# Feature preparation in two passes, alternating 64-row products, and shared sample tiles in one Trainium2 inference kernel

### What does this kernel compute?

```python
kk = k * k_k
kk = kk / jnp.maximum(jnp.sqrt(jnp.sum(kk * kk, axis=-1, keepdims=True)), 1e-12)   # over the 64 of a head
k = k * (1.0 + (iclr - 1.0) * k_a)
...
def step(S, inp):
    r_t, d_t, k_t, v_t, kk_t, a_t = inp
    sa = jnp.einsum('bhvk,bhk->bhv', S, -kk_t)
    S = S * d_t[:, :, None, :] + sa[..., None] * (kk_t * a_t)[:, :, None, :] + v_t[..., None] * k_t[:, :, None, :]
    return S, jnp.einsum('bhvk,bhk->bhv', S, r_t)
```

```python
q = (xb @ w_q).reshape(blk, PEER_HEADS, 2, PEER_HALF)          # 8 heads, 2 x 128
s = jnp.einsum('thcd,hcnd->thcn', q, sub_keys)                  # 128 keys each
s_top, i_top = lax.top_k(s, PEER_TOPK)                          # 16
cand_s = (s_top[:, :, 0, :, None] + s_top[:, :, 1, None, :]).reshape(blk, PEER_HEADS, -1)
best_s, best_pos = lax.top_k(cand_s, PEER_TOPK)
gate = jax.nn.softmax(best_s, axis=-1)
```

### What does the change do?

- Features: a first pass over the columns makes keys, squares, decays and all features but without the norm. The norms of all 16 heads are gathered in 16 rows of one tile, get one square root and one reciprocal, and are spread back over the channels by a product; a second pass multiplies two features by them. The decay's scale moves into the exponentials, the squares to ScalarE, and two multiplications of the pooled part change places. The load of `reset` moves into the phase.
- Chunks and samples: products of 64 rows are issued in turns, one from the lower and one from the upper half of the partitions.
- Selection: heads are taken in the order 0, 4, 1, 5, 2, 6, 3, 7. At an even position only the four prompt tiles are handled; at an odd one the fifth tile holds the sample tokens of both heads of the pair. The first scores come ahead of the second queries. The two copies in the hybrid phase go.

```diff
+ORDER = [0, 4, 1, 5, 2, 6, 3, 7]
+PACK = len(TILES) - 1
+def tiles_in(j):
+    return PACK + j % 2
...
                     if h:
                         pe.wait_ge(s_done, h)
-                    for i, (t0, m) in enumerate(TILES):
+                    parts = [(i, 0, P, h) for i in range(PACK)]
+                    if h % 2:
+                        parts += [(PACK, 0, NS, h - 1), (PACK, NS, NS, h)]
+                    for i, p0, m, j in parts:
+                        t0 = TILES[i][0]
                         for c in range(2):
-                            last = pe.matmul(sc[0:m, i, c, :], qT[:, h % 2, c, t0:t0 + m], keysT[:, 2 * h + c, :],
-                                             start=True, stop=True)
+                            last = pe.matmul(sc[p0:p0 + m, i, c, :], qT[:, j % 4, c, t0:t0 + m],
+                                             keysT[:, 2 * ORDER[j] + c, :], start=True, stop=True)
                     last.then_inc(sc_done, 1)
-                for h in range(PH):
+                queries(0)
+                keys()
+                scores(0)
+                for h in range(1, PH):
                     queries(h)
-                    if h:
+                    if h > 1:
                         scores(h - 1)
-                    else:
-                        keys()
                 scores(PH - 1)
...
                 for h in range(PH):
+                    nt = tiles_in(h)
+                    tiles = [(i, c) for i in range(nt) for c in range(2)]
```

Every VectorE, ScalarE and GpSimd operation of the selection takes `0:nt` tiles instead of all `n`. In the hybrid phase:

```diff
-                sp.dma_start(idx[NS:P, PACK, 0:NPAIR // 2], idx[0:NS, PACK, NPAIR // 2:NPAIR]).then_inc(pair_in, 16)
-                sp.dma_start(sel[NS:P, PACK, 2, 0:PH // 2, :], sel[0:NS, PACK, 2, PH // 2:PH, :]).then_inc(pair_in, 16)
```

The features, VectorE:

```diff
-                    own(dve.tensor_scalar(kk[:, a, :], kh[:, c, :], vecT[:, c, R_KK:R_KK + 1], None, ALU.mult))
-                    dve.tensor_tensor(sq[:, a, :], kk[:, a, :], kk[:, a, :], ALU.mult).then_inc(sq_done, 1)
-                    own(dve.tensor_scalar(lw[:, a, :], cT[:, c, :], DECAY_SCALE, None, ALU.mult))
-                    own(dve.tensor_tensor_scan(c0[:, a, :], reset, lw[:, a, :], 0.0, ALU.mult, ALU.add))
+                    own(dve.tensor_tensor_scan(c0[:, a, :], reset, cT[:, c, :], 0.0, ALU.mult, ALU.add))
...
-                    dve.wait_ge(rt_done, c + 1)
-                    own(dve.tensor_scalar(nr[:, a, :], nr[:, a, :], 1e-12, None, ALU.max))
-                    dve.reciprocal(nr[:, a, :], nr[:, a, :]).then_inc(nr_done, 1)
                     if c:
-                        last_steps(c - 1)
-                last_steps(KD - 1)
+                        last_step(c - 1)
+                last_step(KD - 1)
+                dve.wait_ge(rt_done, 1)
+                own(dve.tensor_scalar(nr[:, :], nr[:, :], 1e-12, None, ALU.max))
+                dve.reciprocal(nr[:, :], nr[:, :]).then_inc(nr_done, 1)
...
+                for c in range(KD):
+                    dve.wait_ge(s_mm, c + 1)
+                    scale = acc[:, c % 2, :, 0:HALF]
+                    dve.tensor_tensor(halves(AR[:, c, 0, :]), halves(AR[:, c, 0, :]), scale, ALU.mult)
+                    dve.wait_ge(b_done, c + 1)
+                    dve.tensor_tensor(halves(bh[:, c, :]), halves(bh[:, c, :]), scale, ALU.mult).then_inc(s_done, 1)
```

ScalarE now makes `kh`, `kk` and the squares from the key product, and GpSimd multiplies `bh`, `kh` and `AR[:, c, 1, :]`, and `bh` once more by `kk`. TensorE sums the squares of a column into 16 rows and spreads the reciprocals back:

```diff
-                        last = pe.matmul(pn[:, h, 0:HALF], hb, sq[:, a, h * HALF:(h + 1) * HALF], start=True, stop=True)
+                        last = pe.matmul(pn[:, h, 0:HALF], hsum[:, RH * c:RH * (c + 1)], sq[:, a, h * HALF:(h + 1) * HALF],
+                                         start=(c == 0), stop=(c == KD - 1))
...
+                        last = pe.matmul(acc[:, c % 2, h, 0:HALF], hspread[:, c, :], nr[:, h * HALF:(h + 1) * HALF],
+                                         start=True, stop=True)
```

The chunk products:

```diff
-                def products(p, s, left, right, done):
-                    i, q, t, a = where(p, s)
-                    g = pg[:, s, :, :, :].rearrange("p b (j x) t -> p (b j) x t", x=2)
+                def products(p, left, right, done):
                     for j in range(4):
-                        ct, p0, h = head(q, j)
-                        last = pe.matmul(g[:, j, :, :], left[p0:p0 + 64, ct, t], right[p0:p0 + 64, ct, :, t],
-                                         start=True, stop=True)
-                    last.then_inc(done[s], 1)
...
+                        for s in range(2):
+                            i, q, t, a = where(p, s)
+                            g = pg[:, s, :, :, :].rearrange("p b (j x) t -> p (b j) x t", x=2)
+                            ct, p0, h = head(q, j)
+                            last = pe.matmul(g[:, j, :, :], left[p0:p0 + 64, ct, t], right[p0:p0 + 64, ct, :, t],
+                                             start=True, stop=True)
+                            if j == 3:
+                                last.then_inc(done[s], 1)
...
+                def front_k(p):
+                    for s in range(2):
+                        pe.wait_ge(lb_done[s], p + 1)
+                    products(p, kh, AR, gk_mm)
```

`front_b` and `front_l` change in the same way, and for the samples:

```diff
-            heads = [(e, ct, 64 * e, 8 * e + ct) for e in range(2) for ct in range(KD)]
+            heads = [(e, ct, 64 * e, 8 * e + ct) for ct in range(KD) for e in range(2)]
```

More of the change, by code:

```diff
@@ L392, in scores @@
                         act.wait_ge(s_used, h - 1)
[L393 to L396, removed]
+                    nt = tiles_in(h)
+                    act.activation(s_sb[:, h % 2, 0:nt, :, :], sc[:, 0:nt, :, :], ACT.Copy).then_inc(s_done, 1)
                 def gate(h):
                     act.wait_ge(off_done, h + 1)
-                    act.activation(ex[:, :, :], off[:, :, :], ACT.Exp).then_inc(ex_done, 1)
-                for h in range(PH):
+                    nt = tiles_in(h)
+                    act.activation(ex[:, 0:nt, :], off[:, 0:nt, :], ACT.Exp).then_inc(ex_done, 1)
+                queries(0)
+                scores(0)
+                for h in range(1, PH):
                     queries(h)
-                    if h:
+                    if h > 1:
                         scores(h - 1)
@@ L468, in _ @@
                     own(last)
-                    dve.tensor_copy(itopf[:, h % 2, :, :, :], itop[:, :, :, :])
+                    dve.tensor_copy(itopf[:, h % 2, 0:nt, :, :], itop[:, 0:nt, :, :])
                     cv = cand
-                    for i in range(n):
+                    for i in range(nt):
                         last = dve.max(best[:, i, 0:8], cv[:, i, :])
                     own(last)
-                    for i in range(n):
+                    for i in range(nt):
                         dve.max_index(pos[:, i, 0:8], best[:, i, 0:8], cv[:, i, :])
@@ L493, in _ @@
[L493 to L502, removed]
+                    dve.tensor_copy(part[:, 0, 0:nt, :], pos[:, 0:nt, :])
@@ new lines, in _ @@
+                    dve.tensor_scalar(part[:, 1, 0:nt, :], pos[:, 0:nt, :], 3, None, ALU.logical_shift_right)
+                    own(dve.tensor_scalar(part[:, 2, 0:nt, :], pos[:, 0:nt, :], 2, None, ALU.logical_shift_right))
+                    own(dve.tensor_copy(partf[:, :, 0:nt, :], part[:, :, 0:nt, :]))
+                    own(dve.tensor_scalar(base[:, 0, 0:nt, :], partf[:, 1, 0:nt, :], -1.0, 0.0, ALU.add, ALU.max))
+                    own(dve.scalar_tensor_tensor(rank[:, 0, 0:nt, :], partf[:, 2, 0:nt, :], -6.0, base[:, 0, 0:nt, :], ALU.add, ALU.max))
@@ new lines, in _ @@
+                    dve.tensor_scalar(base[:, 0, 0:nt, :], rank[:, 0, 0:nt, :], 4.0, 24.0, ALU.mult, ALU.add)
+                    own(dve.tensor_scalar(base[:, 1, 0:nt, :], rank[:, 0, 0:nt, :], 8.0, 8.0, ALU.mult, ALU.add))
+                    own(dve.tensor_tensor(base[:, 0, 0:nt, :], base[:, 0, 0:nt, :], base[:, 1, 0:nt, :], ALU.min))
+                    own(dve.tensor_scalar(base[:, 1, 0:nt, :], rank[:, 0, 0:nt, :], 0.0, 8.0, ALU.is_equal, ALU.mult))
+                    own(dve.tensor_tensor(base[:, 0, 0:nt, :], base[:, 0, 0:nt, :], base[:, 1, 0:nt, :], ALU.subtract))
@@ L503, in _ @@
+                    own(dve.tensor_tensor(rank[:, 1, 0:nt, :], partf[:, 0, 0:nt, :], base[:, 0, 0:nt, :], ALU.subtract))
                     for a in range(2):
-                        dve.tensor_tensor(hit[:, a, :, :, :], bc(rank[:, a, :, :, None], [P, n, TOPK, TOPK]),
-                                          bc(iota16[:, None, None, :], [P, n, TOPK, TOPK]), ALU.is_equal
+                        dve.tensor_tensor(hit[:, a, 0:nt, :, :], bc(rank[:, a, 0:nt, :, None], [P, nt, TOPK, TOPK]),
+                                          bc(iota16[:, None, None, :], [P, nt, TOPK, TOPK]), ALU.is_equal
@@ L515 @@
 DT0 = GTILES * P
-PACK = len(TILES) - 1
-UNITS = [(i, h) for i in range(GTILES) for h in range(PH)] + [(PACK, h) for h in range(PH // 2)]
+UNITS = [(i, h) for i in range(GTILES) for h in range(PH)] + [(PACK, h) for h in range(1, PH, 2)]
 NSET = TOPK * len(UNITS)
@@ L550, in peer_hybrid @@
     row_of = {i: n for n, i in enumerate([0, 1, PACK])}
```

(104 more changed lines are left out.)

103 lines of the change are left out of this document (46 added, 57 removed).

### What did one profiled run look like?

How to read it: one execution, slowest core, us unless ns; L and a number is a source line. 1 busy time by engine, 2 the same in 40 slices (tenths; PEclk the granted TensorE clock), 3 DMA queues, 4 the chain that set the end, 5 groups by cost and what they waited for, 6 DMA issues and landing times. The chain is left out here.

```text
span 5511.7 us, 54596 instructions
## 1 busy us (share of the span) xinstructions
PE 4426.1 (80%) x19590; PEld 3192.4 (58%) x19590; DVE 3161.7 (57%) x6991; ACT 986.4 (18%) x1972; POOL 1966.3 (36%) x1548
## 2 busy tenths in 40 slices
PE   7988678828988888887886899866837988888886
PEld 5466447626655555554555788744625655555554
DVE  1314531698576667776119433243698577777775
ACT  0112310105111111111013222100105211111111
POOL 0000310120566666663003433120120565666663
PEclk9975769969999999998888888757968999999998
DMA  2320121203999999997120000112203899999998
GB/s 87 85 72 1 32 82 66 69 0 110 355 409 409 409 410 409 409 409 265 48 73 16 1 1 1 22 41 80 71 0 105 334 409 409 409 409 409 409 409 311
DMA packets 426733, 1109.97 MB, mean 201 GB/s; under 512 B 71740, under 2 KB 178973, under 8 KB 426006
## 3 DMA queue, kind: packets, MB, share of 16 engines
q0 software_dynamic: 184320, 671.17, 30.7%
q1 hardware_dynamic: 242150, 435.38, 22.4%
HBM read 1062.95 MB, written 46.08 MB: 201 GB/s over the span
## 5 line engine op out<-in xcount | busy, mean ns | idle before, releaser
L617 POOL DMA_INDIRECT fg_ug<-in_peer_u,f_idx x320 | 402.2, 1257 | 385.5 <-DVE fg_act_in L725 315.9
L617 POOL DMA_INDIRECT gg_ug<-in_peer_u,g_idx x320 | 385.3, 1204 | 359.6 <-DVE gg_act_in L725 298.7
L743 DVE SCALAR_TENSOR_TENSOR gg_xacc<-gg_vg,gg_wgt,gg_xacc 128x1024 f32<-128x1024 f32 x320 | 411.2, 1285 | 139.5 <-DMA gg_vg<-in_peer_v,g_idx 130.1
L872 PE MATMUL gg_out<-gg_dv,gg_gl 128*128 128x512 f32 x1024 | 467.2, 600 | 25.1 <-DVE gg_gl L713 24.8
L863 PE MATMUL fg_hid<-f_hT,fg_uT 128*128 128x256 f32 x2048 | 484.9, 392 | 0.0
L863 PE MATMUL gg_hid<-g_hT,gg_uT 128*128 128x256 f32 x2048 | 478.7, 388 | 0.0
L872 PE MATMUL fg_out<-fg_dv,fg_gl 128*128 128x512 f32 x1024 | 463.9, 596 | 12.7 <-DVE fg_gl L713 12.7
L743 DVE SCALAR_TENSOR_TENSOR fg_xacc<-fg_vg,fg_wgt,fg_xacc 128x1024 f32<-128x1024 f32 x320 | 411.9, 1287 | 92.5 <-DMA fg_vg<-in_peer_v,f_idx 82.4
L725 DVE CUSTOM_DVE_ANT_0 gg_ug<-gg_ug,gg_px 128x1024 f32<-128x1024 f32 x320 | 391.6, 1227 | 115.7 <-DMA gg_ug<-in_peer_u,g_idx 114.3
L624 POOL DMA_INDIRECT gg_vg<-in_peer_v,g_idx x320 | 368.5, 1152 | 204.9 <-DVE gg_xacc L743 135.2
L725 DVE CUSTOM_DVE_ANT_0 fg_ug<-fg_ug,fg_px 128x1024 f32<-128x1024 f32 x320 | 391.1, 1225 | 73.4 <-DMA fg_ug<-in_peer_u,f_idx 72.7
(11 more groups left out here) (593 smaller groups left out, 7327.2 us busy)
## 6 DMA issues: line engine op xcount, KB each, us to landing
fg_du<-in_peer_u SPq DMA_DIRECT2D x128, 512.0 KB, 9.0
fg_dv<-in_peer_v SPq DMA_DIRECT2D x128, 512.0 KB, 6.8
gg_du<-in_peer_u SPq DMA_DIRECT2D x128, 512.0 KB, 9.0
gg_dv<-in_peer_v SPq DMA_DIRECT2D x128, 512.0 KB, 6.8
awg_wt<-in_mix_w_out SPq DMA_DIRECT2D x4, 2048.0 KB, 7.5
fs_wt<-in_peer_w_q SPq DMA_DIRECT2D x8, 1024.0 KB, 5.6
scratch_gates<-fg_late SPq DMA_DIRECT2D x32, 256.0 KB, 2.6
fg_gates<-scratch_gates SPq DMA_DIRECT2D x16, 512.0 KB, 8.9
```

What stands on the lines that cost most here:

```text
L617: pool.indirect_dma_start(out=ug[:, n % NSLOT, :], out_offset=None, in_=u_rows, in_offset=bass.IndirectOffsetOnAxis(ap=index(n), axis=0)). ...
L743: dve.scalar_tensor_tensor(xacc[:, r, :], vg[:, g % NSLOT, :], wgt[:, s % 2, k:k + 1], xacc[:, r, :], ALU.mult, ALU.add).then_inc(v_done, 1)
L872: last = pe.matmul(out[:, r, 512 * c:512 * c + 512], gl[:, b % 2, r * P:(r + 1) * P], dv[:, b % 2, 512 * c:512 * c + 512], start=(b == 0), ...
```

### What were the times without the change?

| | |
|---|---|
| median of 3 runs | 5518.75 us (5513.37 to 5528.03) |
| the profiled execution's own time | 5513.6 us |
| its span | 5511.7 us |
| TensorE busy, share of the span | 4426.1 us (80%) |
| VectorE busy | 3161.7 us (57%) |
| GpSimd busy | 1966.3 us (36%) |
| ScalarE busy | 986.4 us (18%) |
| mean granted TensorE clock | 0.874 of full speed |

### What was expected?

VectorE was taken to bound the selections, TensorE the first feature pass. Selections 46 us plus features and load 23 us made 69 us, chunks 5 us worse and samples 5 us better: 5452 us, range 5422 to 5492.

### Faster or slower?

The edit saved 1.4% of the run time.

The changed kernel takes 5445.75 us (median of 4 runs, 5434.33 to 5463.12) against 5523.39 us for the kernel before (4 runs in the same comparison). The ratio is 0.986, with a 95% interval of 0.9819 to 0.9901: 78 us less by the medians, 55 to 100 us by the interval. The profiled execution took 5463.12 us, its span is 5461.3 us, so the two profiled spans lie 50.4 us apart.

A forecast was written before the change was run, and what follows sets the result against it.

The forecast's parts named there:

- Selections, 23 us each forecast: Both selections, bound by VectorE: 15 us from fewer tiles and 8 us from an earlier second head, 46 us for two.
- Four tiles instead of five: Selections: about 5 us goes wherever a head has four tiles, at positions 2, 4 and 6, 15 us a selection.
- The earlier first scores: Selections: position 0 starts earlier, but VectorE still idles some 15 us after it; the second head starts only 8 us earlier.
- Features, 20 us forecast: Feature stretch: from 139 us to 115 to 120 us, 20 us less, by losing eight wide reciprocals and other VectorE operations.
- 3 us for the load: Feature phase: 3 us more saved because the reset load has no phase of its own.
- the pace: First feature pass: TensorE sets it with about 96 us of products, while VectorE needs some 50 us.
- The tail behind the first pass: Features: square root, one reciprocal, spread products and sixteen multiplications take 18 us.
- Chunks, 5 us worse forecast: Chunk phase: quicker alternating products against waiting for the masks of both units, together 5 us worse over eight pairs.
- halved products would nearly pay for the common waits: Chunks: alternation should about halve the 25.5 us of chunk products; with the waits for both units, net 5 us worse.
- Samples, 5 us forecast: Sample phase: the sample products, issued in alternating halves, gain 5 us.
- The way to be slower: 256-column products don't overlap, chunk fronts lengthen 4 us in eight pairs, second feature pass hides nothing: 5540 us; slower 0.03.

### Why was the prediction right, and where it was not?

The main cause of the measured gain is work taken from VectorE where VectorE sets the pace: the two selections became 44.9 us shorter (22.9 and 22.0) and the feature phase 33.5 us. The new fronts of the chunk phase (64-row products in turns, and with them a wait for both units ahead of each group) took 32.4 us of that back, and the stretch with the samples gave 12.1 us. The kernel went from 5523.39 to 5445.75 us; 5452 us had been forecast. That the number came so close is luck in two ways. The terms of the sum were wrong in both directions: the chunks were 27 us worse than forecast, the features 13.5 us and the samples 7 us better. And the altered stretches account for 58 us only, 9 less than the 67 us forecast, while the medians lie 78 us apart; the other 20 us are not located. (The terms as written add up to 69 us, which is 5450 us; 5452 is two less.)

*Selections, 23 us each forecast.* Right in size and in mechanism. Four tiles instead of five were to save about 5 us at each of three heads and saved 4.1 (28.0 us a head before, 23.9 after); heads with five tiles gave 0.6 us each besides (27.4 us). The earlier first scores were to be worth only some 8 us, since the second head's scores stay behind the third head's queries, and the second head did start 8.3 us earlier; the wait left in front of it was 14.14 us, 15 had been forecast. With the selection alone changed the kernel took 5465.52 us against 5528.27, and the two selections 45.8 us less. Nothing of it was lost in the expert phase behind.

*Features, 20 us forecast, and 3 us for the load.* The direction was right; the size was not. Cut at the same instructions, the phase went from 149.6 to 116.1 us. The load of the reset mask and the weights are awaited ahead of that cut: TensorE idled 9.32 us there before and 7.85 us after, so the load gave 1.5 us and not 3. The first error is the base: 139 us was a window that began 11.5 us behind the first key product and left the wait for the weights out, while the forecast for after, 115 to 120 us, counted that wait. Cut alike it was 158.9 us before (9.3 + 149.6) and 124.0 us after. Its own terms, 9.3, 96 and 18 us, add up to 123, not to 115 to 120.

The second error is in the pace. TensorE was to set the first pass with 96 us, and some 50 us of VectorE work to lie beneath it. TensorE did work through its part without a gap, in 82.7 us (2874.7 to 2957.4) and at a granted clock of 0.97. But VectorE was busy 79 us up to the end of its own part at 2967.9 us, and ended it 10.5 us after TensorE: the two are nearly balanced, and VectorE closes the pass. Its work was not 50 us because the operations left on it were stretched: the product of `kh` with its factor took 1572 ns on average where it had taken 759 ns. VectorE's timeline over one column of the changed kernel has hardly a gap:

```profile
2919.36 1.84 DVE L2343 SCALAR_TENSOR_TENSOR rft_rk<-r_kh,top_vecT,r_AR 128x576 f32<-128x576 f32 x1
2921.13 1.95 DVE L2321 SCALAR_TENSOR_TENSOR r_AR<-rft_kk,rft_c 128x576 f32<-128x576 f32 x1
2923.12 2.44 DVE L2328 TENSOR_TENSOR_SCAN rft_c<-rft_rb,rf_cT 128x576 f32<-128x576 f32 x1
...
2926.65 0.76 DVE L2336 TENSOR_TENSOR rft_c<-rft_cc,rf_cT 128x576 f32<-128x576 f32 x1
2927.32 1.71 DVE L2337 TENSOR_SCALAR rft_tt<-r_bh,top_vecT,rft_oka 128x576 f32<-128x576 f32 x1
2929.07 1.84 DVE L2340 TENSOR_TENSOR r_kh<-r_kh,rft_tt 128x576 f32<-128x576 f32 x1
2930.94 1.84 DVE L2343 SCALAR_TENSOR_TENSOR rft_rk<-r_kh,top_vecT,r_AR 128x576 f32<-128x576 f32 x1
```

This column takes 11.6 us (2930.94 - 2919.36), the others 10.4 to 11.6 us; TensorE's take 10.2 us. The stretch goes with GpSimd. The same product in the second column, before GpSimd has started, and GpSimd's product that runs while the one at 2929.07 us does:

```profile
2894.70 0.76 DVE L2340 TENSOR_TENSOR r_kh<-r_kh,rft_tt 128x576 f32<-128x576 f32 x1 [2.55 <-ACT rft_sq L2386]
...
2928.68 1.62 POOL L2369 TENSOR_TENSOR r_kh<-r_kh,rft_ei 128x576 f32<-128x576 f32 x1
```

All eight instances sort this way: 0.76 us in the two columns where no GpSimd product runs, 1.84 to 1.86 us in the six where one does. In the kernel before, GpSimd waited for the reciprocal in every column, and the stretched operations were others (`bh`, 1949 ns), which the change took off VectorE; the stretch passed to those that stayed. The Trainium skill says in its page "SBUF — State Buffer", section "Terms", that VectorE and GpSimd share one pair of ports, and that the loser "fully blocks". The trace agrees: GpSimd's product ends at 2930.30 us, and VectorE's, which started 0.4 us behind it, at 2930.91 us. No run here moved the GpSimd work away, so what the stretch costs the phase is not measured. That the reciprocals carried most of the gain is shown: with them alone made cheap in the kernel before, the phase took 125.4 us, 24.2 us less.

The tail behind the first pass was put at 18 us and took 23 us from VectorE's last step at 2967.9 us to the first transpose at 2990.8 us. The spread products ran at a granted clock of 0.50, the lower of its two levels, and gave a column every 1.9 us, and VectorE waited some 0.5 us for each.

*Chunks, 5 us worse forecast.* The two effects named, quicker products and a later start of the next group, both occur, and the size was off by 27 us: the phase became 32.4 us longer. The step that failed is that halved products would nearly pay for the common waits. Issued in turns, sixteen records of 256 columns took 2.00 us instead of 2.94, a third less and not half. Against that, each of the last two of a pair's three groups of products waits until the masks of both units (four heads by 128 tokens each) are done: the second group starts 4.7 us after the first instead of 3.4 us, and TensorE's wait ahead of it in the first pair went from 0.48 to 2.71 us. The front of a pair, up to its first level product, grew from some 10.4 us in every pair to between 12.1 and 14.2 us, 20.5 us over the eight pairs. The other 12.0 us lie behind the fronts, in code that did not change. They go with the clock: the six full parts took 47.5 to 47.8 us at a granted clock of 0.92 to 0.93, 52.8 us at 0.82 and 54.4 us at 0.79, and the clock of the whole phase fell from 0.89 to 0.85.

With the old order put back in the changed kernel the phase took 454.6 us and the whole 5423.42 us. With the common waits kept and only the alternation taken out, the phase took 501.1 us and its fronts 103.2 us, against 104.1 us with it. So the common waits made the phase longer, and in the fronts the alternation bought nothing for them. That the waits also brought the clock down is argued: four kernels with the old front have the phase at 454.6 to 457.6 us, with a clock of 0.89 or 0.90, and the two kernels with common waits have 0.85 and 0.83. The Trainium skill, page "TensorEngine Tiling (Array Packing)", section "PSUM Bottleneck", warns that tiling "speeds up TensorE but not PSUM evacuation"; the trace agrees, the masks of both units being read from PSUM in a row of four operations, one every 0.6 us.

*Samples, 5 us forecast.* The two groups of 64-row products with 128 columns gained what was forecast, from 5.8 to 3.2 us and from 5.9 to 3.4 us between first and last start. The stretch gave 12.1 us in this execution. Some 4.6 us more came from the state products, which the change does not touch: they were busy 13.8 us at a granted clock of 0.50, and 9.1 us with the clock at 0.82. The remainder was not traced, and the same sample code took 353.3 and 359.4 us in two other kernels against 350.6 here and 362.7 before. So 3 to 12 us is what the runs show of the change.

*The way to be slower*, chunk fronts 4 us longer in each of eight pairs and nothing else gained, was partly right in its first half: 2.6 us on average. The other parts outweighed it. Its price was not worked out, either: eight times 4 us is 32 us, more than the 21 us between 5518.75 and the 5540 us named.

### What carries over to other kernels?

Before two independent streams are interleaved on TensorE, look at what waits behind each: if another engine empties the results one after another, the next group could start once the first stream's results were emptied, and interleaving makes it wait for both. Keep the order for the sample products, where one wait follows both halves anyway, and drop it for the chunks, where the old order made the phase 35 us shorter. When work is taken off an engine, the durations of what is left are not safe either: here VectorE's product took 0.76 us alone and 1.84 us beside GpSimd's, and which operations meet GpSimd's moved with the change. An operation that costs by its free size should be gathered across partitions: one reciprocal over 16 rows costs what one over 128 did, so the count is what counts. And compare two versions of a stretch only from the same first instruction to the same last one.

### What did the runs show of the hardware that was not expected?

- The reciprocal of 16 partitions by 576 took 3741 ns, that of 128 by 576 took 3753 ns.
- The clamp ahead of it took 1642 ns on 16 partitions, and 453 ns on 128 partitions in the kernel before. The changed kernel's timeline at that place, with GpSimd beside it:

```profile
2967.21 1.91 POOL L2369 TENSOR_TENSOR r_kh<-r_kh,rft_ei 128x576 f32<-128x576 f32 x1
2967.79 1.64 DVE L2349 TENSOR_SCALAR rft_nr<-rft_nr 16x576 f32<-16x576 f32 x1
2969.08 1.61 POOL L2370 TENSOR_TENSOR r_AR<-r_AR,rft_e 128x576 f32<-128x576 f32 x1
2969.47 3.74 DVE L2350 RECIPROCAL rft_nr<-rft_nr 16x576 f32<-16x576 f32 x1
```

  The clamp starts while GpSimd's product runs and ends 0.3 us after it (2969.43 against 2969.12 us). The reciprocal, of one input too, runs beside GpSimd for 2.6 of its 3.74 us without such a stretch.
- The same wait does not always bring the clock down. With common waits and the units apart, the second group of a pair came behind an idle time of 1.8 us in all eight pairs. It took 4.3 to 4.6 us in three of them, with a granted clock of 0.70 or 0.71 over the front, and 2.9 us in the other five, with 0.95. The group in the third pair, to set beside that of the first (4.49 us):

```profile
3112.73 2.94 PE L2505 MATMUL rch_pg<-r_AR,r_kh 64*128 64x256 f32 x16 [1.76 <-DVE rch_Lr L2697]
```

- Code ahead of every change took 958.7 to 979.5 us in six kernels' profiled executions. A difference of 20 us between two spans can lie wholly in there.
